# Loading two q/k weight tiles ahead of adaLN blocks at the head of a diffusion-trunk kernel

**Profiler page.** How to read it: one execution, slowest core, us unless ns; L and a number is a source line. 1 busy time by engine, 2 the same in 40 slices (tenths; PEclk the granted TensorE clock), 3 DMA queues, 4 the chain that set the end, 5 groups by cost and what they waited for, 6 DMA issues and landing times.

```text
span 1332.4 us, 16116 instructions
## 1 busy us (share of the span) xinstructions
PE 1283.7 (96%) x6217; PEld 1013.8 (76%) x6217; DVE 1014.6 (76%) x986; ACT 830.9 (62%) x968; POOL 51.9 (4%) x82
## 2 busy tenths in 40 slices
PE   5899998999999989999999999999999999999997
PEld 1666656788886877788888888888888888888785
DVE  0584786555555874789898888898888898898898
ACT  2444364533335475577777777777777777777873
POOL 1102100000001000000000000000000000000200
PEclk9999999999999999899999999999999999999999
DMA  9979978866656744589999999999999999999993
GB/s 350 349 267 287 354 231 300 282 216 220 220 188 204 229 159 134 183 287 373 371 379 372 334 383 379 382 379 358 365 378 378 378 379 343 375 378 378 387 380 136
DMA packets 291189, 413.89 MB, mean 311 GB/s; under 512 B 15533, under 2 KB 223688, under 8 KB 291044
## 3 DMA queue, kind: packets, MB, share of 16 engines
q1 hardware_dynamic: 282048, 391.23, 84.3%
q0 software_dynamic: 5520, 17.36, 4.0%
q10 hardware_dynamic: 3540, 4.21, 0.9%
HBM read 404.09 MB, written 5.55 MB: 307 GB/s over the span
## 4 chain that ended last, share of the span: by engine, by line
PE 82%; DMA 6%; DVE 6%; ACT 3%; issue 1%; SPq 1%; POOL 0%; DVEq 0%; ACTq 0%
PE bank L2062 79%; DMA raw<-in_w_ada 3%; DVE w_lo L571 2%; PE bank L2418 2%; DMA raw<-in_ev_w_in 1%; ACT w_hi L564 1%; SPq L694 1%; DMA arena<-in_moe_w 1%; ACT arena L1243 1%; PE bank L2118 1%; DMA Gb<-gate_rows 0%; DVE sml L1808 0%; DMA gate_rows<-stage 0%; DVE arena L1387 0%; SPq L703 0%
## 5 line engine op out<-in xcount | busy, mean ns | idle before, releaser
L571 DVE TENSOR_TENSOR w_lo<-raw,w_hi 128x2048 fp32r<-128x2048 f32 (+1 forms) x238 | 543.1, 2283 | 150.2 <-ACT w_hi L564 139.2
L564 ACT CAST w_hi<-raw 128x2048 fp32r<-128x2048 f32 (+1 forms) x238 | 451.6, 1899 | 117.7 <-PE bank L2062 74.9
L2062 PE MATMUL bank<-w_hi,x_hi 128*128 128x512 f32 x1072 | 429.6, 401 | 5.2 <-DVE w_lo L571 3.0
L2062 PE MATMUL bank<-w_hi,x_lo 128*128 128x512 f32 x1072 | 419.1, 391 | 0.0
L2062 PE MATMUL bank<-w_lo,x_hi 128*128 128x512 f32 x1072 | 417.4, 389 | 0.0
L2062 PEld LDWEIGHTS bank<-w_hi,x_hi 128*128 128x128 f32 x1072 | 201.3, 188 | 49.2 <-issue 6.4
L2062 PEld LDWEIGHTS bank<-w_hi,x_lo 128*128 128x128 f32 x1072 | 201.2, 188 | 44.4
L2062 PEld LDWEIGHTS bank<-w_lo,x_hi 128*128 128x128 f32 x1072 | 201.8, 188 | 38.6 <-issue 0.2
L571 DVE TENSOR_TENSOR w_lo<-arena,w_hi 128x2048 fp32r<-128x2048 f32 x88 | 201.7, 2292 | 33.7 <-ACT w_hi L564 33.4
L564 ACT CAST w_hi<-arena 128x2048 fp32r<-128x2048 f32 x88 | 168.6, 1916 | 24.6 <-PE bank L2062 24.0
L2062 PE MATMUL bank<-w_hi,g_hi 128*128 128x512 f32 x440 | 172.0, 391 | 2.3 <-DVE g_lo L1689 2.3
(11 more groups left out here) (314 smaller groups left out, 848.8 us busy)
## 6 DMA issues: line engine op xcount, KB each, us to landing
raw<-in_moe_w SPq DMA_DIRECT2D x352, 512.0 KB, 6.3
arena<-in_moe_w SPq DMA_DIRECT2D x176, 512.0 KB, 6.4
raw<-in_w_ada SPq DMA_DIRECT2D x88, 512.0 KB, 7.0
raw<-in_ff_w SPq DMA_DIRECT2D x66, 512.0 KB, 4.5
raw<-in_ev_w_in SPq DMA_DIRECT2D x28, 512.0 KB, 7.9
raw<-in_at_w_qkv SPq DMA_DIRECT2D x12, 512.0 KB, 5.3
raw<-in_ev_w_out SPq DMA_DIRECT2D x8, 512.0 KB, 4.7
Gb<-gate_rows POOLq DMA_DIRECT2D x8, 512.0 KB, 5.1
```

What stands on the lines that cost most here:

```text
L564: nc.scalar.copy(w_hi[t % SPL][:, c], place[:, c]).then_inc(hi_ok, 1)
L571: nc.vector.tensor_tensor(w_lo[t % SPL][:, c], raw_slot(n)[0][:, c], w_hi[t % SPL][:, c].bitcast(F32), ALU.subtract).then_inc(lo_ok, 1)
L2062: return pe.matmul(out, lhsT, rhs, start=start, stop=stop)
```

**Old kernel.**

| | before |
|---|---|
| median of 3 runs | 1336.72 us (1333.28 to 1338.05) |
| the profiled execution: its time, its span | 1334.25 us, 1332.4 us |
| busy share of the span: PE, DVE, ACT, POOL | 96%, 76%, 62%, 4% |
| chain that ended last: PE, DMA, DVE, ACT | 82%, 6%, 6%, 3% |
| mean granted TensorE clock | 0.991 |
| HBM read; mean rate over the span | 404.09 MB; 307 GB/s |

**Computes.**

```python
mod = silu(cond) @ w_ada[0] + b_ada[0]            # shift, scale, gate (x2); 12 blocks of 512 columns
h   = rmsnorm(x, g) * (1 + scale) + shift
u   = h @ w_in                                     # 1536 Hyena columns, then q, k, v, o (512 each), 16 gates
y   = concat(hyena_mixer(u[:, :1536]),             # sine-MLP filters, spectra, long convolutions
             mlstm_bidir(q, k, v, gates, state))   # gate scans, weighted scores, states
x   = x + gate * (concat_y @ w_out)
# then: dense SwiGLU; layer 1: windowed attention and a top-2-of-8 SwiGLU over 8 experts (most of the time)
```

**Change tried.** The tiles `IN[2]` and `IN[3]` come right behind `IN[1]` in the stream, ahead of adaLN blocks 4 and 5, and the later blocks are spread between the tiles of v, Hyena and o. The splits move forward in ScalarE's and VectorE's order, and on TensorE the adaLN halves are placed anew: halves 8 and 9 stood ahead of the first projection and now stand behind the second and the third, the third projection moves ahead of the filter's last layer, and each later block moves along. Four of the filler products (`idle_products`) ahead of the first projection go.

```diff
         put_in(columns(w_in, base_q, TW)[0])
-        put_ada(4)
-        put_ada(5)
         for i in range(1, 4):
             put_in(columns(w_in, base_q + TW * i, TW)[0])
-            if i < 3:
-                put_ada(5 + i)
+            if i > 1:
+                put_ada(2 + i)
+        BETWEEN = [(0, 0), (1, 0), (1, 1), (2, 0), (2, 1), (3, 0), (4, 0)]
...
-                if h == 0:
-                    put_ada(8 + i)
+                if (i, h) in BETWEEN:
+                    put_ada(6 + BETWEEN.index((i, h)))
...
+            high(IN[2])
             take_proj(0, lambda b: sc.copy(gcol, b[0:16, 0:G * T]))
+            high(IN[3])
             filter_sines(0)
             filter_sines(1)
-            high(IN[2])
             take_proj(1, two_heads(qT, 0))
-            high(IN[3])
+            take_proj(2, two_heads(qT, 1))
+            high(IN[4])
             eng.wait_ge(f_tap, 1)
...
-            take_proj(2, two_heads(qT, 1))
-            high(IN[4])
             eng.wait_ge(g_in, 1)
...
+            high(IN[5])
             take_proj(3, two_heads(kT, 0))
-            high(IN[5])
...
             low(IN[1])
+            low(IN[2])
             eng.wait_ge(ld_h, 16 * 5)
             filter_args(0)
+            low(IN[3])
             eng.wait_ge(turned, 4)
             v_.tensor_copy(selq, bc(C("quad", ROWS), P)).then_inc(sel_ok, 1)
             filter_args(1)
-            low(IN[2])
+            low(IN[4])
...
-            magnitudes(0)
-            magnitudes(1)
-            low(IN[3])
...
-            low(IN[4])
+            magnitudes(0)
+            magnitudes(1)
+            low(IN[5])
             eng.wait_ge(ld_h2, 16)
             normalised(0)
-            low(IN[5])
...
-            ada(2)
-            turn_rows(0)
+            ada_half(4)
+            turn_half(0, 0)
+            ada_half(5)
+            turn_half(0, 1)
+            ada_half(6)
             eng.wait_ge(idr_ok, 1)
-            ada_half(6)
-            idle_products(1, 5)
+            idle_products(1, 4)
             ada_half(7)
             idle_products(1, 3)
             ada_cols(0)
-            idle_products(1, 13)
-            ada_half(8)
-            idle_products(1, 5)
-            ada_half(9)
+            idle_products(1, 15)
...
             proj(1, IN[1], None)
+            ada_half(8)
             eng.wait_ge(f_sin, 1)
...
-            ada(5)
+            proj(2, IN[2], None)
+            ada_half(9)
             eng.wait_ge(ld_h3, 16)
...
-            ada(6)
-            proj(2, IN[2], None)
+            proj(3, IN[3], None)
+            ada(5)
+            proj(4, IN[4], None)
             eng.wait_ge(pz, 6)
...
-            proj(3, IN[3], None)
-            ada(7)
-            proj(4, IN[4], None)
             mixer_half(5, 0)
-            ada(8)
+            ada(6)
...
             mixer_half(7, 0)
-            ada(9)
+            ada(7)
...
             mixer_half(7, 1)
+            ada(8)
...
             mixer_half(9, 0)
-            ada(10)
+            ada(9)
...
             mixer_half(9, 1)
+            ada(10)
```

**Effect.** Run time went up by 1.5%.

The changed kernel takes 1355.53 us (1354.28 to 1357.14) against 1335.34 us (1333.28 to 1338.05) of the kernel before: a ratio of 1.0148, with a 95% interval of 1.0121 to 1.0176. It is slower by about 20 us; 1334.0 us and at most 1340.0 us had been predicted. The profiled execution after took 1356.53 us, its span is 1354.6 us.

The account below looks back on a forecast made before the run. TensorE was taken as the tighter engine from 40 to 100 us. Idle time of 3.6 us and perhaps 1 us, less 1.9 us of moved work, gave about 2.5 us gained: 1334.0 us, range 1327.0 to 1340.0 us.

Parts of the forecast that it names:

- TensorE's idle time: Waits for adaLN tiles, splits and a sine to be removed: 3.6 us up to 100 us, perhaps 1 us behind it.
- two moved adaLN halves: Halves 8 and 9, until now done while TensorE waited ahead of the first projection, go behind later projections: 1.9 us cost.
- the sum: 3.6 us of idle time up to 100 us, perhaps 1 us behind it, less 1.9 us of moved work: about 2.5 us.
- Idle time taken from TensorE, about 2.5 us gained.: Earlier q/k tiles fill the transfers' gap at 60 to 80 us; later stages carry about 2.5 us to the end.
- TensorE sets the pace: Between 40 and 100 us TensorE, busy 18.27, 18.92 and 19.21 us of each 20, is the tighter engine.
- TensorE waits for the filter and gate chains, two waits of 3 us, about 1343 us.: Chains behind more splits and a third projection end late: two new waits of some 3 us plus 1.9 us, about 1343 us.
- The way to the other side: Strongest case for a slower kernel: late filter and gate chains, about 1343 us; slower by over 0.5% had chance 0.12.

**Why the prediction was wrong.**

**Main cause of the measured outcome.** The change also re-spaces the later stream: an adaLN block comes behind each of the projection tiles `IN[7]` to `IN[11]`, where before two projection tiles stood between blocks. With this re-spacing alone, and every q/k tile left where it was, the kernel took 1355.33 us against 1334.95 us, the full loss; with it taken out of the changed kernel, 1342.43 us. TensorE came to wait for the projection tiles `IN[10]` and `IN[12]`, two halves of Hyena columns. `IN[12]` is issued when TensorE has done adaLN block 10, in both kernels. From there to the end of its second split takes 16.8 us in the changed kernel (11.91 us of transfer, 1.91 and 2.30 us of splits, issue and hand-over) and took 17.5 us before. The old order gave TensorE 18.65 us of other work in that time; the new one, which has the product with `IN[10]` and two weight logs ahead of block 10 rather than behind it, ends the block at 147.94 us and has work until 158.23 us, 10.3 us, so it waited 6.57 us. `IN[10]` came late in the same way: it is issued at 117.91 us, when block 8 is done, and ScalarE could split it from 130.33 us only. ScalarE takes two filter spectra behind that split, so TensorE waited 4.44 us for these ahead of the weight logs:

```profile
130.33 1.90 ACT L563 CAST w_hi<-raw 128x2048 fp32r<-128x2048 f32 x1 [11.68 <-DMA raw<-in_ev_w_in]
132.13 1.07 ACT L1047 COPY arena<-bank 128x512 f32<-128x512 f32 x2
```

With the spectra taken first the kernel took 1347.88 us.

**The step that failed.** Beyond saying that no product of the projections and no byte changes, the prediction priced only TensorE's idle time (3.6 us up to 100 us, perhaps 1 us behind it) and two moved adaLN halves (1.9 us). It took the later adaLN blocks as moved along at no cost. In a ring of four buffers the order also sets the lead: how much work TensorE has between freeing a buffer and needing the tile that goes there. That term stood in no part of the sum, and it was the result. The profile before gives a median of 7.9 us from issue to landing for these tiles; with the two splits (1.91 and 2.29 us) that makes an estimate of about 12.1 us, already more than the 10.3 us of work that the new order leaves (one product, one block, two weight logs). The trace after has 11.91 us for the transfer of `IN[12]`, and 16.8 us for the whole way.

**"Idle time taken from TensorE, about 2.5 us gained."** Near the right size at first, but it did not last. The product with `IN[5]` starts at 77.47 us rather than 84.06, with four adaLN halves fewer done (two halves are 1.92 us), so the true lead is about 2.8 us. It ended with the next tile: the second split of `IN[6]` stands on VectorE behind the filter's normalising and the gate scans and ended at 90.49 us, only 1.1 us earlier than before (91.55 us). TensorE, which starts that product 0.11 us after the split in both kernels, stood still for 5.23 us. VectorE's and TensorE's timelines after:

```profile
76.16 1.88 PE L2061 MATMUL bank<-arena,ones 128*128 128x512 f32 x4
...
77.29 3.36 DVE L1386 RECIPROCAL arena<-bank 128x512 f32<-128x512 f32 x1 [3.29 <-PE bank L2061]
...
87.61 0.68 DVE L1526 SCALAR_TENSOR_TENSOR xn<-arena,cst 40x512 f32<-40x512 f32 x1
88.22 2.27 DVE L570 TENSOR_TENSOR w_lo<-raw,w_hi 128x2048 fp32r<-128x2048 f32 x1
```

From 18.3 to 19.2 us busy of each 20 the prediction concluded that TensorE sets the pace. Here VectorE's order decided when it could go on. Part of that is the change's own doing: before its first reciprocal VectorE waited 3.29 us for the filter's sums on TensorE (the first row), which the new order puts behind the projections of `IN[3]` and `IN[4]`, at 76.16 us rather than 66.44. That an earlier place of these sums would have kept the lead was not tried. With the later tiles left in pairs (1342.43 us), the product with `IN[12]` starts only 0.4 us earlier than before, with four adaLN halves (3.84 us) still to do: where the sum had a gain, the q/k move had lost some 3.5 us by there.

**"TensorE waits for the filter and gate chains, two waits of 3 us, about 1343 us."** The way to the other side was named in kind: new waits behind the splits. (On the 1336.72 us of before, its 6 us and 1.9 us make 1344.6 us.) One of the three waits, the 5.23 us at `IN[6]`, is that one: with the slow clock behind it, it turned the lead into a lag of about 4.8 us at 98.15 us (0.9 us later than before, with four halves fewer done). The two others come from late weight tiles, and the clock stood in no part of the sum.

**The clock.** Behind each of the three waits the granted clock falls to the lower level of 1.2 GHz for a while: 0.50 is granted from 90.6 to 94.0 us, from 133.3 to 139.0 us and from 164.8 to 169.0 us. The half product with `IN[6]` takes 7.55 us (90.60 to 98.15 us) rather than 5.56 us (91.66 to 97.22 us), the first weight logs 5.32 us rather than 2.87 us, the half behind them 7.45 us rather than 5.56 us, that with `IN[12]` 7.96 us rather than 5.62 us: 8.7 us in all. With filler products in the waits the stretches of 20 us stay at 1.00 and the kernel took 1349.96 us. The Trainium skill, "TensorE: Matmul & The Clock Gate", section "HAM oscillation — how this bites in real kernels", says that a wait for a transfer can throttle the products that follow it. The trace agrees, with 0.83 granted from 160 to 180 us behind the late `IN[12]`. The wait ahead of `IN[6]` was for a split and not for a transfer, and 0.83 was granted there too, from 80 to 100 us.

**The account.** Waits of 5.2, 4.4 and 6.6 us (16.2 us, of which the kernel before has 1.4 us at `IN[5]` and `IN[7]`) and 8.7 us of slow clock, less the lead of about 2.8 us, make 20.7 us; at the end of the product with `IN[12]` the kernel is 22.0 us behind (172.76 and 150.76 us) and the spans differ by 22.2 us.

**Open.** Stream and TensorE order were re-spaced together in both runs that tried the re-spacing, so which of the two costs how much was not tried apart. Nor was the q/k move with the left-over blocks at a better place; of the 7.5 us that remain with the pairs kept, 4.1 us lie in slower transfers of the gate rows, whose cause stays open.

**What to carry to other kernels.**

In a ring of buffers that different engines free, count for each tile the work that the consumer has between the release that lets it be loaded and its use, and set the trace's transfer and split times against it; keep tiles whose buffers a split frees early together rather than one between tiles that the consumer itself frees. When an edit moves one thing forward and re-spaces the rest to fit, price the re-spacing too. A wait of several us on TensorE can cost more than its length: count the half-clock stretch behind it.

**What the runs showed of the hardware that was not expected.**

A wait of 4.4 to 6.6 us on TensorE was followed by about 2 us lost to the lower clock in each of the four pieces of work behind the three waits, 8.7 us beside 16.2 us of waiting. With fillers no stretch from 80 to 200 us shows less than 1.00. Behind the wait of 2.00 us in the run with the spectra first the clock stayed at 1.00 (the half product with `IN[12]` took 5.58 us). What one wait costs in clock is not fixed: behind the same 5.2 us at `IN[6]` the half product took 6.97, 7.55 and 8.36 us in three kernels, rather than 5.56 us.

From its last issue to its landing the transfer of the same tile `IN[12]`, behind nearly the same order of issues, took 8.21 us (spectra first), 11.91 us (the changed kernel), 13.05 us (re-spacing alone) and 14.31 us (fillers). The median of all these tiles in the profile before, 7.9 us, lies below all four.
